# Expert weights in transfers of 1 MB for two neighbouring slots, with one semaphore a pair, in place of transfers of 512 KB

## The chip, the core and the metric

One core of a Trainium2 chip. The metric is the device time of one execution, in microseconds (us). The core has five engines with a program each: TensorE (PE, matmuls), VectorE (DVE), ScalarE (ACT), GpSimd (POOL) and SyncE (SP), which here only issues transfers. They meet at semaphores. Transfers of all queues run on the core's 16 DMA engines.

## What is computed

A decoder layer over 2048 tokens of width 1024: a mixer of gated linear attention and retention heads, then a mixture of experts in which each token goes to 4 of 32 experts. The change touches the mixture alone:

```python
logits = (hf @ w_router + b_router).astype(jnp.float32)
top_val, top_idx = lax.top_k(logits, TOP_K)          # 4 of 32
weights = jax.nn.softmax(top_val, axis=-1)
...                                                  # tokens sorted by expert: xs, group_sizes
gu = lax.ragged_dot(xs, w_gu, group_sizes) + b_gu[sorted_e]      # 1024 -> 2 x 1024
gate, up = jnp.split(gu, 2, axis=-1)
gate = jnp.minimum(gate, 7.0); up = jnp.clip(up, -7.0, 7.0)
act = (up + 1.0) * (gate * jax.nn.sigmoid(1.702 * gate))
out = lax.ragged_dot(act, w_down, group_sizes) + b_down[sorted_e]
y = zeros.at[tok].add(out * weights[order][:, None])
```

All of it in float32. An expert's weights are 12 MB.

## The kernel before

The layer runs in phases: modulation, projection, mixer, then `phase_tokens` (output projection, router, and from about 1227 us on the experts), then a final norm. The experts are the greater part of the time.

**Groups.** The tokens of an expert are cut into tiles of 128. Up to four tiles of one expert form a group, and a group is one turn of a loop that every engine runs over at most `NG` groups; the number of tiles `G.T` is read from a table at run time. Each group needs all of its expert's weights once, whether it has one tile or four.

**Chunks and pieces.** A group goes through six column chunks of 512 columns: c = 0 (gate) and 1 (up) make the first half of the activations, c = 2 and 3 the second half, c = 4 and 5 are w_down. A chunk of weights, 1024 x 512, is cut along its rows into four pieces of 256 rows, 512 KB each: piece n = 4 c + j, 24 pieces a group. A piece is two of the eight row blocks (`SK = 2`) that TensorE multiplies by.

**The way of a piece.**

1. SP issues its load into `raw`, a ring of `RAW = 8` slots in SBUF (slot n mod 8), once `lo_done` says that VectorE has finished with the piece that was there eight pieces ago (L1774, L1775). A group's turn on SP's queue loads its own pieces 8 to 23 and the next group's 0 to 7, after the bias load (L1778, 1 MB written, `b_gu` broadcast).
2. ScalarE waits for the landing and for TensorE to have finished with the old contents of this part of `whi` (two chunk buffers, seen in the trace as `weights_first` for even and `weights_split` for odd chunks), then copies the rounded high part (L1860, `hi_done`).
3. VectorE subtracts it from `raw`: the low part `wlo` (L1953, `lo_done`).
4. TensorE makes three matmuls for each row block and tile (`split_product`, L116 to L118): high x high, high x low, low x high. It waits for each piece's `lo_done` at the chunk's first tile.

**The order around it.** ScalarE and VectorE take everything in program order. VectorE's program for a group is, for c = 0 to 3: the low parts of the four pieces of chunk c + 1, then for each tile the results of chunk c (`gate_bias`, L1976, for even c; `up_times_gate`, L1987, L1991, L1993, for odd c). ScalarE's is:

```python
for n in range(4 * PIECES, 4 * PIECES + PIECES // 2):       # pieces 16, 17
    weights_hi(g, n, G.chunks_before(3))
for t in range(GT):
    with act.If(G.T > t):
        gate(1, t)
for n in range(4 * PIECES + PIECES // 2, 5 * PIECES + PIECES // 2):   # 18 to 21
    weights_hi(g, n, G.chunks_before(n // PIECES - 1))
activations_hi(1, 0)
```

In chunk 4 TensorE does the first four row blocks, then needs the second half of the activations: it transposes them (L2082) when `act_done` of L1993 has come, ScalarE and VectorE split them (L1882, L2010), and TensorE goes on.

**Other traffic.** GpSimd's queue fetches the rows of the next group's tokens (L1801, one indirect transfer of 512 KB a tile) once the present group's rows are transposed, and adds results to `y_rows` in DRAM (L1838, an accumulating scatter for each tile and each of chunks 4 and 5).

The first eight pieces of all are loaded earlier, in the router's phase (L1321), and the change leaves them.

Of the kernel before, what the change touches and what calls it, by code (L numbers as in the profile page):

```python
# [54 lines left out]
PIECES = 4  # L55
SK = KD // PIECES
RAW = 2 * PIECES
# [96 lines left out]
def pieces_of(raw):  # L154

    return raw[:].rearrange("p a s n -> p (a s) n").rearrange("p (r s) n -> p r s n", s=SK)


def expert_piece(A, expert, n):

    c, rows = n // PIECES, slice(n % PIECES * SK, (n % PIECES + 1) * SK)
    w, col = (A["w_gu"], (c % 2) * D + (c // 2) * N) if c < 4 else (A["w_down"], (c - 4) * N)
    return w.rearrange("o e (s p) n -> p (o e) s n", p=P)[:, bass.ds(expert, 1), rows, col:col + N]

# [1060 lines left out]
def routing_programs(nc, k, A, keep):  # L1225
# [56 lines left out]
    def sync(sp):  # L1282
# [37 lines left out]
        for n in range(RAW):  # L1320
            sp.dma_start(raw[:, n], expert_piece(A, 0, n)).then_inc(first_in, 16)  # L1321
# [343 lines left out]
def expert_programs(nc, k, A, keep):  # L1665
# [5 lines left out]
    NCH, NGU = 6, 4  # L1671
    raw = pieces_of(keep["raw"])
# [23 lines left out]
    rows_left, LEFT = keep["rows_left"], 5  # L1696
    y_out = [y_out0, y_out1]
    mm_piece = [k.sem(f"mm_piece{j}") for j in range(PIECES - 1)] + [mm_done]
    raw_in = [k.sem(f"raw_in{s}") for s in range(RAW)]
    gu_b = A["b_gu"].rearrange("o e n -> (o e) n")  # L1700
    MOST_GATE = SIG * LIMIT / (1.0 + np.exp(-SIG * LIMIT))

# [14 lines left out]
    def field(eng, g, f, most):  # L1717
        return eng.value_load(table[0:1, bass.ds(g * FIELDS + f, 1)], min_val=0, max_val=most)

    def load_word(eng, g):  # L1720

        return eng.value_load(word[0:1, bass.ds(g, 1)], min_val=0, max_val=WORD - 1)

    def tiles_in(w):
        return w & 7
# [31 lines left out]
    def sync(sp):  # L1757
        sp.wait_ge(rows_left, LEFT)
        sp.sem_inc(hi_done, PIECES)
        sp.sem_inc(lo_done, RAW + PIECES)  # L1760
        sp.sem_inc(read_done, 1)
        sp.wait_ge(rows_in, 16)
        sp.dma_start(g2[:], keep["mods"][:, 3]).then_inc(g2_in, 16)
        sp.wait_ge(word_set, 1)
        sp.wait_ge(rows_in, tiles_in(load_word(sp, 0)) * 16)
        sp.sem_inc(wait_carrier, 1)
        count = field(sp, 0, COUNT, NG)
        with sp.Fori(0, NG) as g:
            with sp.If(count > g):
                G = Group(sp, g)  # L1770
                expert = field(sp, g, EXPERT, E - 1)

                def load(n, of):
                    sp.wait_ge(lo_done, G.pieces(n - RAW + 1))  # L1774
                    sp.dma_start(raw[:, n % RAW], expert_piece(A, of, n % (PIECES * NCH))).then_inc(raw_in[n % RAW], 16)  # L1775

                sp.wait_ge(act_done, G.before * 2 + 1)
                sp.dma_start(bias[:], gu_b[bass.ds(expert, 1), :].rearrange("o n -> (o n)").partition_broadcast(P)  # L1778
                             ).then_inc(bias_in, 16)
                for n in range(RAW, PIECES * NCH):  # L1780
                    load(n, expert)
                next_expert = field(sp, g + 1, EXPERT, E - 1)
                with sp.If(G.nT > 0):
                    for n in range(PIECES * NCH, PIECES * NCH + RAW):
                        load(n, next_expert)
                sp.nop()

# [57 lines left out]
    def scalar(act):  # L1845
# [8 lines left out]

        def weights_hi(g, n, freed):

            act.wait_ge(raw_in[n % RAW], (g * (PIECES * NCH // RAW) + n // RAW + 1) * 16)
            c, j = n // PIECES, n % PIECES
            act.wait_ge(mm_piece[j], freed)
            nc.scalar.copy(whi[c % 2][:, j * SK:(j + 1) * SK], raw[:, n % RAW]).then_inc(hi_done, 1)  # L1860
# [14 lines left out]
        with act.Fori(0, NG) as g:  # L1875
            with act.If(count > g):
                G = Group(act, g)
# [19 lines left out]
                for n in range(PIECES, 2 * PIECES + PIECES // 2):  # L1897
                    if n % 2 == 0 and n // 2 - 1 < GT:
                        own_rows_hi(n // 2 - 1)
                    weights_hi(g, n, G.chunks_before(n // PIECES - 1))  # L1900
# [6 lines left out]
                for n in range(2 * PIECES + PIECES // 2, 4 * PIECES):  # L1907
                    weights_hi(g, n, G.chunks_before(n // PIECES - 1))
# [3 lines left out]
                for n in range(4 * PIECES, 4 * PIECES + PIECES // 2):  # L1912
                    weights_hi(g, n, G.chunks_before(3))
# [155 lines left out]
    def tensor(pe):  # L2069
# [22 lines left out]
        with pe.Fori(0, NG) as g:  # L2092
            with pe.If(count > g):
# [55 lines left out]
                pe.nop()  # L2149

    return sync, gpsimd, scalar, vector, tensor


def phase_tokens(nc, k, A, keep):
# [5 lines left out]
    with ExitStack() as ctx:  # L2160
        kr = Kit(nc, ctx, "rou")
        route = routing_programs(nc, kr, A, keep)
    k.signals += kr.signals
    expert = expert_programs(nc, k, A, keep)

    with nc.Block() as block:
# [151 lines left out]
```

## Time and profile before

| | us |
|---|---|
| median of 3 runs | 4119.27 (4119.03 to 4123.2) |
| the profiled execution, by its own time | 4121.83 |
| its span, first to last instruction | 4120.1 |
| TensorE busy | 3904.0 (95%) |
| VectorE busy | 2352.0 (57%) |
| ScalarE busy | 1530.1 (37%) |
| GpSimd busy | 567.1 (14%) |
| DMA, mean over the span | 185 GB/s |

The mean granted TensorE clock is 0.976 of full speed. A row of a group of instructions gives its line, engine and operation, what it writes and reads, its count, then busy us and mean ns of one, then the idle time of the engine ahead of it and what ended most of it. In timelines the first two numbers are start and length in us, a bracket at the end is the idle time ahead. Busy shares are means over stages that have different limits.

### The profile page before, as it was taken

What the parts mean: (1) busy time and instruction counts of PE and PEld (TensorE: products, weight loads), DVE (VectorE), ACT (ScalarE), POOL (GpSimd) and SP (SyncE); (2) the same over time, 40 slices, a digit from 0 to 9 for tenths busy, and PEclk for the clock granted to TensorE, in tenths of its full rate; (3) what the DMA queues carried; (4) which work ended last, traced back from release to release, by engine and by line L of the source; (5) the groups of instructions that cost most, each with busy time, mean ns of one, the idle gap of its engine ahead of it and who ended that gap; (6) DMA issues with size and microseconds to landing.
All of it is one profiled execution on the core that took longest, in us unless ns stands there. A gap on an engine that the chain in (4) does not pass through costs nothing. (4 is left out here: it accounts for less than half of the span.)

```text
span 4120.1 us, 64304 instructions
## 1 busy us (share of the span) xinstructions
PE 3904.0 (95%) x18356; PEld 3205.4 (78%) x18357; DVE 2352.0 (57%) x3725; ACT 1530.1 (37%) x2258; POOL 567.1 (14%) x600
## 2 busy tenths in 40 slices
PE   7999999898979999999999999999999999999993
PEld 4888788787868878878778888878888788888782
DVE  5263342795765764554675666586565656444742
ACT  3222321662223542342453444364343434322532
POOL 1110110111221111101110201111110211111102
PEclk9999999899989999999999999999999999999997
DMA  6442441764345774565684777597575856544826
GB/s 240 156 133 87 156 142 57 251 208 153 133 143 186 244 266 122 153 221 137 201 280 165 222 241 229 151 344 226 167 222 177 258 166 220 163 122 114 268 96 188
DMA packets 347524, 763.09 MB, mean 185 GB/s; under 512 B 29849, under 2 KB 29906, under 8 KB 342818
## 3 DMA queue, kind: packets, MB, share of 16 engines
q1 hardware_dynamic: 289138, 600.04, 42.3%
q0 software_dynamic: 55120, 151.68, 15.0%
q10 hardware_dynamic: 3200, 10.53, 0.6%
q8 instruction: 37, 0.61, 0.1%
q14 instruction: 29, 0.24, 0.0%
HBM read 653.81 MB, written 108.33 MB: 185 GB/s over the span
## 5 line engine op out<-in xcount | busy, mean ns | idle before, releaser
L1860 ACT CAST weights_split<-weights_raw 128x1024 fp32r<-128x1024 f32 x420 | 431.4, 1054 | 536.3 <-PE tok_bank_acc L118 487.2
L116 PE MATMUL tok_bank_acc<-weights_first,weights_split 128*128 128x512 f32 x1264 | 506.2, 401 | 11.4 <-DVE weights_first L1953 9.3
L1953 DVE TENSOR_TENSOR weights_split<-weights_raw,weights_split 128x1024 fp32r<-128x1024 f32 x420 | 490.7, 1220 | 22.0 <-ACT weights_split L1860 13.0
L116 PE MATMUL tok_bank_acc<-weights_split 128*128 128x512 f32 x1264 | 498.4, 394 | 0.8 <-DVE weights_split L1953 0.8
L1953 DVE TENSOR_TENSOR weights_first<-weights_raw,weights_first 128x1024 fp32r<-128x1024 f32 x416 | 483.8, 1219 | 20.7 <-ACT weights_first L1860 18.8
L117 PE MATMUL tok_bank_acc<-weights_split 128*128 128x512 f32 x1264 | 495.6, 392 | 0.0
L118 PE MATMUL tok_bank_acc<-weights_split 128*128 128x512 f32 x1264 | 495.4, 392 | 0.0
L118 PE MATMUL tok_bank_acc<-weights_first,weights_split 128*128 128x512 f32 x1264 | 494.3, 391 | 0.0
L117 PE MATMUL tok_bank_acc<-weights_first,weights_split 128*128 128x512 f32 x1264 | 493.7, 391 | 0.0
L1838 POOL DMA_INDIRECT y_rows<-tok_act_row,tok_token x123 | 199.6, 1622 | 2130.3 <-DVE tok_act_row L2022 2080.7
L1860 ACT CAST weights_first<-weights_raw 128x1024 fp32r<-128x1024 f32 x416 | 425.5, 1050 | 168.8 <-PE tok_bank_acc L118 125.9
L116 PE MATMUL pro_bank_acc<-pro_w_hi,pro_h_hi 128*128 128x512 f32 x896 | 356.0, 397 | 2.3 <-DVE pro_h_lo L590 2.0
L117 PE MATMUL pro_bank_acc<-pro_w_lo,pro_h_hi 128*128 128x512 f32 x896 | 351.4, 392 | 0.0
L118 PE MATMUL pro_bank_acc<-pro_w_hi,pro_h_lo 128*128 128x512 f32 x896 | 351.0, 392 | 0.0
L2022 DVE SCALAR_TENSOR_TENSOR tok_act_row<-tok_bank_acc,tok_share,tok_g 128x512 f32<-128x512 f32 x123 | 92.2, 749 | 362.6 <-PE tok_bank_acc L118 362.6
L1987 DVE SCALAR_TENSOR_TENSOR tok_gate_up<-tok_bank_acc,tok_bias 128x512 f32<-128x512 f32 x158 | 109.0, 690 | 332.2 <-PE tok_bank_acc L118 331.6
L116 PEld LDWEIGHTS tok_bank_acc<-weights_first,weights_split 128*128 128x128 f32 x1264 | 238.1, 188 | 62.2 <-issue 12.1
L116 PEld LDWEIGHTS tok_bank_acc<-weights_split 128*128 128x128 f32 x1264 | 239.6, 190 | 51.2 <-DVE weights_split L1953 1.7
L118 PEld LDWEIGHTS tok_bank_acc<-weights_split 128*128 128x128 f32 x1264 | 239.5, 189 | 50.9
L117 PEld LDWEIGHTS tok_bank_acc<-weights_split 128*128 128x128 f32 x1264 | 239.5, 189 | 49.5
L118 PEld LDWEIGHTS tok_bank_acc<-weights_first,weights_split 128*128 128x128 f32 x1264 | 237.8, 188 | 51.0
L117 PEld LDWEIGHTS tok_bank_acc<-weights_first,weights_split 128*128 128x128 f32 x1264 | 238.6, 189 | 44.9
(327 smaller groups left out, 6594.1 us busy)
## 6 DMA issues: line engine op xcount, KB each, us to landing
weights_raw<-in_w_gu SPq DMA_DIRECT2D x560, 512.0 KB
weights_raw<-in_w_down SPq DMA_DIRECT2D x280, 512.0 KB
tok_bias<-in_b_gu SPq DMA_DIRECT2D x35, 1024.0 KB
early_w_raw<-in_w_in POOLq DMA_DIRECT2D x14, 2048.0 KB, 11.1
proj<-pro_stage SPq DMA_DIRECT2D x112, 256.0 KB, 2.0
pro_w_ada<-in_w_ada POOLq DMA_DIRECT2D x64, 256.0 KB, 3.5
mix_late<-proj SPq DMA_DIRECT2D x48, 256.0 KB, 3.7
mod_w_ada<-in_w_ada SPq DMA_DIRECT2D x8, 1024.0 KB, 16.0
```

Source lines behind the costliest of these rows:

```text
L116: nc.tensor.matmul(out, act_hi, w_hi, start=first, stop=False)
L117: nc.tensor.matmul(out, act_hi, w_lo, start=False, stop=False)
L118: return nc.tensor.matmul(out, act_lo, w_hi, start=False, stop=last)
L1838: pool.indirect_dma_start(out=keep["y"][c - NGU], out_offset=bass.IndirectOffsetOnAxis(ap=token[:, t:t + 1], axis=0), in_=weighted_at(c, t ...
L1860: nc.scalar.copy(whi[c % 2][:, j * SK:(j + 1) * SK], raw[:, n % RAW]).then_inc(hi_done, 1)
L1953: nc.vector.tensor_tensor(wlo[c % 2][:, rows], raw[:, n % RAW], whi[c % 2][:, rows], ALU.subtract).then_inc(lo_done, 1)
L1987: nc.vector.scalar_tensor_tensor(out=gu[:, u], in0=acc[:, bank(c, t)], scalar=1.0, in1=bias[:, column(c):column(c) + N], op0=ALU.add, op1= ...
L2022: nc.vector.scalar_tensor_tensor(out=weighted_at(c, t), in0=acc[:, bank(c, t)], scalar=share[:, t:t + 1], in1=g2[:, cols], op0=ALU.mult, o ...
```

## The change

A load now fills two neighbouring slots, n and n + 1 for even n, with 1 MB: four row blocks of the same chunk instead of two. It waits until both slots are free, that is for the low part of the second. The two pieces of a pair are counted by one semaphore, which reaches its next multiple of 16 when the whole pair has landed; ScalarE waits for that before it takes either piece. The casts, the low parts and the matmuls stay as they are, piece by piece. There are 12 weight loads a group instead of 24.

```diff
-def expert_piece(A, expert, n):
+def expert_piece(A, expert, n, pieces=1):
 
-    c, rows = n // PIECES, slice(n % PIECES * SK, (n % PIECES + 1) * SK)
+    c, rows = n // PIECES, slice(n % PIECES * SK, (n % PIECES + pieces) * SK)
...
-    raw_in = [k.sem(f"raw_in{s}") for s in range(RAW)]
+    PAIR = 2
+    raw_in = [k.sem(f"raw_in{s}") for s in range(RAW // PAIR)]
...
                 def load(n, of):
-                    sp.wait_ge(lo_done, G.pieces(n - RAW + 1))
-                    sp.dma_start(raw[:, n % RAW], expert_piece(A, of, n % (PIECES * NCH))).then_inc(raw_in[n % RAW], 16)
+                    sp.wait_ge(lo_done, G.pieces(n + PAIR - RAW))
+                    slots = raw[:, n % RAW:n % RAW + PAIR].rearrange("p r s n -> p (r s) n")
+                    sp.dma_start(slots, expert_piece(A, of, n % (PIECES * NCH), PAIR)
+                                 ).then_inc(raw_in[n % RAW // PAIR], 16)
...
-                for n in range(RAW, PIECES * NCH):
+                for n in range(RAW, PIECES * NCH, PAIR):
                     load(n, expert)
                 next_expert = field(sp, g + 1, EXPERT, E - 1)
                 with sp.If(G.nT > 0):
-                    for n in range(PIECES * NCH, PIECES * NCH + RAW):
+                    for n in range(PIECES * NCH, PIECES * NCH + RAW, PAIR):
                         load(n, next_expert)
...
-            act.wait_ge(raw_in[n % RAW], (g * (PIECES * NCH // RAW) + n // RAW + 1) * 16)
+            act.wait_ge(raw_in[n % RAW // PAIR], (g * (PIECES * NCH // RAW) + n // RAW + 1) * 16)
```

## Rows read from the trace of the kernel before

**Rows 1.** The page (groups: count | busy us, mean ns | idle before).

```profile
PE 3904.0 (95%) x18356; PEld 3205.4 (78%) x18357; DVE 2352.0 (57%) x3725; ACT 1530.1 (37%) x2258; POOL 567.1 (14%) x600
...
L1953 DVE TENSOR_TENSOR weights_split<-weights_raw,weights_split 128x1024 fp32r<-128x1024 f32 x420 | 490.7, 1220 | 22.0 <-ACT weights_split L1860 13.0
...
L1987 DVE SCALAR_TENSOR_TENSOR tok_gate_up<-tok_bank_acc,tok_bias 128x512 f32<-128x512 f32 x158 | 109.0, 690 | 332.2 <-PE tok_bank_acc L118 331.6
...
tok_bias<-in_b_gu SPq DMA_DIRECT2D x35, 1024.0 KB
```

**Rows 2.** Windows of groups: PE, PEld, DVE, ACT, POOL busy; PEclk; DMA; GB/s.

```profile
2027.90:2065.20 37.30, 35.16 (x161) 28.38 (x159) 34.35 (x37) 24.23 (x27) 7.50 (x7) 1.00 0.92 314
2135.00:2175.30 40.30, 36.73 (x162) 29.78 (x160) 34.75 (x37) 24.25 (x27) 9.27 (x9) 0.96 0.96 327
...
2669.30:2706.50 37.20, 35.26 (x161) 28.45 (x160) 34.24 (x37) 25.91 (x29) 4.92 (x6) 1.00 0.89 296
...
sum 396.90, PE 359.55 PEld 287.07 DVE 348.52 ACT 249.00 POOL 80.03; mean PE 35.96 PEld 28.71 DVE 34.85 ACT 24.90 POOL 8.00
...
2065.20:2135.00 69.80, 69.43 (x320) 57.32 (x321) 46.91 (x54) 33.93 (x39) 8.04 (x8) 1.00 0.80 261
...
2175.30:2317.80 142.50, 140.25 (x641) 115.61 (x641) 64.65 (x82) 40.65 (x51) 14.27 (x12) 0.99 0.48 139
```

**Rows 3.** The tile weights_raw: what ended its engines' idle time (us, times).

```profile
  PE tok_bank_acc L118: 613.1, 324
  DMA weights_raw<-in_w_gu: 75.7, 56
...
  DMA weights_raw<-in_w_down: 13.8, 39
```

**Rows 4.** The waits of the whole span (us in total, times, longest).

```profile
PE tok_bank_ta L2082 <- DVE tok_act_row L1993: 36.5, 24, 3.9
```

**Rows 5.** The timeline of VectorE in the one-tile group from 2027.9 us.

```profile
2047.56 4.62 DVE L1953 TENSOR_TENSOR weights_first<-weights_raw,weights_first 128x1024 fp32r<-128x1024 f32 x4
2052.09 0.68 DVE L1987 SCALAR_TENSOR_TENSOR tok_gate_up<-tok_bank_acc,tok_bias 128x512 f32<-128x512 f32 x1
```

**Rows 6.** The timeline of ScalarE in the same group.

```profile
2049.54 1.05 ACT L1860 CAST weights_first<-weights_raw 128x1024 fp32r<-128x1024 f32 x1 [0.19 <-DMA weights_raw<-in_w_down]
```

**Rows 7.** The timeline of ScalarE in the one-tile group from 2135.0 us.

```profile
2149.53 1.05 ACT L1860 CAST weights_split<-weights_raw 128x1024 fp32r<-128x1024 f32 x1 [2.31 <-DMA weights_raw<-in_w_gu]
2153.29 1.05 ACT L1860 CAST weights_split<-weights_raw 128x1024 fp32r<-128x1024 f32 x1 [2.71 <-DMA weights_raw<-in_w_gu]
...
2159.85 1.06 ACT L1860 CAST weights_first<-weights_raw 128x1024 fp32r<-128x1024 f32 x1 [0.19 <-DMA weights_raw<-in_w_down]
```

**Rows 8.** The timeline of VectorE in that later group.

```profile
2159.69 2.48 DVE L1953 TENSOR_TENSOR weights_first<-weights_raw,weights_first 128x1024 fp32r<-128x1024 f32 x2 [0.25 <-ACT weights_first L1860]
```

**Rows 9.** The timeline of TensorE in that later group.

```profile
2164.01 0.66 PE L2082 MATMUL tok_bank_ta<-keep_const,tok_act_row 128*128 128x128 f32 x4 [2.08 <-DVE tok_act_row L1993]
```

**Rows 10.** The timeline of SP's queue in the group from 2027.9 us (issues only).

```profile
2031.39 3.78 SPq L1775 DMA_DIRECT2D weights_raw<-in_w_gu  x4
```

**Rows 11.** Windows around an issue, and of stretches in which transfers queue.

```profile
2031.40:2032.40 1.00, 1.00 (x7) 0.81 (x6) 1.00 (x2) 0.48 (x1) 0.24 (x1) 1.00 0.88 68
...
2027.60:2031.40 3.80, 3.80 (x18) 3.15 (x17) 2.15 (x3) 2.88 (x4) 1.56 (x1) 1.00 0.21 38
1519.90:1521.00 1.10, 1.10 (x6) 0.91 (x6) 1.10 (x2) 1.10 (x2) 0.00 (x0) 1.00 0.05 17
...
6.00:20.00 14.00, 11.76 (x21) 5.05 (x22) 2.31 (x7) 0.00 (x0) 0.00 (x0) 1.00 1.04 390
2722.00:2742.00 20.00, 15.11 (x68) 11.15 (x69) 16.11 (x18) 14.02 (x17) 0.01 (x1) 1.00 1.04 391
```

**Rows 12.** Windows: after a wait, and the four-tile group that kept its clock.

```profile
2166.00:2170.00 4.00, 4.00 (x16) 3.30 (x15) 4.00 (x6) 3.47 (x5) 0.00 (x0) 0.75 1.03 373
...
3663.00:3803.80 140.80, 138.55 (x641) 114.42 (x641) 63.12 (x80) 37.51 (x48) 15.20 (x13) 1.00 0.43 119
```

## The prediction, made before the changed kernel had run

> **What bounds the kernel now.** I read the page first. TensorE is busy for 3904.0 of 4120.1 us, so what a change is worth depends on where TensorE still waits [rows 1]. The expert phase (from about 1227 to 4055 us) is 35 groups: 35 bias loads, and 158 gate results, two a tile, hence 79 tiles of 128 tokens [rows 1]. The names in the matmuls' rows change with each column chunk, which gives each group's start; counting matmuls between starts gives ten groups of one tile, twelve of two, seven of three and six of four (10 + 24 + 21 + 24 = 79).
>
> Then the windows by group. A group of two tiles takes 69.8 us with TensorE busy for 69.43, one of four 142.5 with 140.25 busy, and its DMA engines are at 0.80 and 0.48: TensorE bounds these, and weights come early [rows 2]. A one-tile group is another matter. The ten take 396.9 us together, 39.7 each; the fastest takes 37.2, and TensorE is busy for 35.2 to 36.7 of the three shown [rows 2]. DMA is at 0.89 to 0.96 there, and the two engines that split the weights are nearly full: VectorE is busy for 34.35 of 37.3 us [rows 2]. The excess of the ten over 37.2 us is 396.9 - 372 = 25 us. That is about all the time in which the weight stream costs anything.
>
> Next, who waits for weights. ScalarE's casts (L1860) waited for a landing 95 times, 89.5 us in all, against 324 waits for TensorE to release a buffer [rows 3]. TensorE waits at the activation transposes (L2082) for VectorE's L1993, 36.5 us in 24 waits [rows 4]. The timeline of a one-tile group shows how the two are joined. VectorE's program puts the low parts of pieces 16 to 19 ahead of up_times_gate; L1987 starts at 2052.09, when that run of four ends [rows 5]. Piece 19's cast starts at 2049.54, right after a wait for its landing [rows 6]. In a later group the same holds with less slack: cast 19 at 2159.85 [rows 7], the last two low parts end at 2159.69 + 2.48 = 2162.17 [rows 8], and the transposes start at 2164.01 after 2.08 us of idle TensorE [rows 9]. So the chain that ends a one-tile group is: piece 19 lands, cast, low part, up times gate, transposes, second half of chunk 4.
>
> **The change, part by part.**
>
> *Fewer, larger transfers.* 840 issues become 420. An issue costs SP about 0.37 us, but they follow each other at (3.78 - 0.37)/3 = 1.14 us, which is VectorE's pace of freeing slots [rows 10]. SP is waiting, so the saved issues are worth 0. What would hide their cost is that wait.
>
> *Rate of the stream.* The startup loads of w_ada have just the new size and row length: 1024 KB, 2 KB rows. In their stretch the engines moved 390 GB/s; with 512 KB pieces queued behind each other they move 391 [rows 11]. Both are at a full share (1.04). I take 0 for the rate; the ends kept for it are 0 and the 25 us above.
> By the Trainium skill, DMA: Bandwidth & Descriptors, section Rules for kernel authors, a DMA should be at least 1 MiB for the most bandwidth, and its fit is 2.0 us + bytes/436e3. By that fit alone 512 KB costs 3.2 us and 1 MB 4.4, so a stream of transfers one after another would speed up by nearly a third; the trace doesn't agree for a queued stream, where 512 KB at 391 GB/s is 1.34 us [rows 11]. The sum by that rule is the faster rival below.
>
> *A landing counts only when both pieces are there.* Piece 18's cast now waits for what was piece 19's landing. From there the serial work is one cast (1.05) [rows 6], then two low parts, the second started 1.13 us after the first: a low part is 1.22 us long by its row on the page, and four take 4.62 when nothing is between them, (4.62 - 1.22)/3 = 1.13 [rows 1, 5]. So piece 19's low part ends 1.05 + 1.13 + 1.22 = 3.4 us after the landing. Before, it took 2047.56 + 4.62 - 2049.54 = 2.6 us in the first group (VectorE was still on 16 to 18) [rows 5, 6] and 2162.17 - 2159.85 = 2.3 in the later one [rows 7, 8]. The delay is 0.8 and 1.1 us. I worked the same subtraction through all ten: eight lie at 0.8 to 1.2 us, and in two, where piece 19 had waited in ScalarE's or VectorE's queue after it landed, it is about 0.1. Eight times 1.0 plus two times 0.1 is 8.2 us. Everything behind it is in series with TensorE: later groups with more tiles are bound by TensorE and give nothing back.
> Pieces 14 and 15 add to it only where they land late: in the later group casts start at 2149.53 and 2153.29 [rows 7], so the pair makes piece 14 wait 3.8 us longer and TensorE stall in chunk 3 by some 1.6 us. But that stall lies ahead of the same join at L2082 and is not added to the 1.1; the later of the two sets the end.
>
> *A pair is issued only when its second slot is free.* That is 1.13 us later for the first piece. Where transfers are queued it costs 0. It bites where the queue had run dry, ahead of piece 12 of a one-tile group: DMA is at 0.21 until the issue at 2031.39 [rows 10, 11]. But the scatter of the last results then has DMA at 0.88 in the next us, at 68 GB/s, so not with these pieces [rows 11]; and a lone piece reaches the engines only about 1 us after its issue: DMA is at 0.05 in the 1.1 us from 1519.9, where one had just been issued into an idle queue [rows 11]. So of the 1.13 us I take 0.4 as lost, ends 0 and 1.13. Ten groups: 4 us, ends 0 and 11.
>
> *The clock.* TensorE waits more in one-tile groups, right where it already waits. After the 2.08 us wait the granted clock fell from 2.4 to 1.2 GHz for a few us in that group (mean 0.75 over the next four) [rows 9, 12], and once in each of five of the six four-tile groups: 142.5 us at clock 0.99 against 140.8 at 1.00 where it stayed [rows 2, 12]. A dip costs 1.7 us. Eight one-tile groups kept the full clock; of these I take two to lose it, 3.4 us, ends 0 and 8 x 1.7 = 14.
>
> *The bias load, the wait on lo_done, the semaphores.* The last pair of a round waits for the same low part as the last piece did, so the bias behind it on SP's queue is issued as before; four fewer semaphores cost nothing. The order on ScalarE is as before, but gate(1, 0) and the transposes' copies are queued behind casts that wait for pairs: they are late by no more than the casts are, already counted.
>
> Sum: 8.2 + 4 + 3.4 = 15.6 us. The profiled execution took 4121.83 us by its own time for a span of 4120.1, 2.6 us (0.06%) above the median of 4119.27, so I put the sum on the median: 4134.9 us, +0.38%.
>
> **The rivals.** Within 0.2% (8.2 us), about what a measurement of this kernel can tell from no change, counts as the same.
>
> *Absorbed.* The first of a pair is late, yet ScalarE and VectorE catch up before the join. For it: ScalarE is busy for only 24.2 of 37.3 us [rows 2]. Against it: the join needs the pair's second low part, and 3.4 us of serial work is a floor. If three of the eight groups have 0.5 us of unseen slack, and neither the late issue nor the clock costs anything: +4 us or so, 4123 us.
>
> *A faster stream.* One mechanism, in one place: pieces 12 to 19 of one-tile groups land sooner, since 1 MB transfers are more efficient. It wins once eight pieces arrive 1.0 + 0.4 us sooner than now, 13% of their 8 x 1.35 us. In full it could give back the 25 us of excess: 4094 us. The two rates of 390 and 391 GB/s speak against it [rows 11]. The skill's rule above is this rival.
>
> *More expensive.* The late issue costs its full 1.13 us and every one-tile group gets its clock dip: 8.2 + 11 + 14 = 33 us, 4152 us. Against it: the scatter that covers the start, and eight groups that wait at L2082 now and keep their clock.
>
> **How the numbers follow.** The sum's mechanism 0.62; absorbed 0.25; faster stream 0.06; more expensive 0.07. Slower by over 0.2%: 0.62 less 0.02, for the mechanism's low end (8.2 + 0 + 0), plus 0.07 = 0.67. Same: 0.25 + 0.02 = 0.27. Faster: 0.06. The low end of the range, 4119, leaves the faster stream out; the high end, 4146, takes in all eight dips (8.2 + 4 + 14 = 26 us) or the full late issue (8.2 + 11 + 3.4 = 23), not both.
>
> **What would show it.** After the change: one-tile groups 1 to 3 us longer each, groups of more tiles as they are; the idle time before L2082 above 36.5 us by some 10, with L1987 starting about 3.4 us after a landing in each one-tile group; 391 GB/s as before in queued stretches; more stretches at half clock at the ends of one-tile groups. The prediction is wrong if DMA moves more than 400 GB/s in those stretches, if the two casts of a pair don't start back to back after a wait for DMA, or if groups of two and more tiles change.

## The result, and the profile after

The change makes the kernel slower, by a little. Over 20 runs of each kernel the medians are 4119.98 us before (4115.53 to 4123.2) and 4129.34 us after (4121.49 to 4135.67). The ratio is 1.0022 with a 95% interval of 1.0015 to 1.0029: 9.1 us, between 6 and 12. The forecast was 4134.9 us, and the line that it drew between "slower" and "the same", 8.2 us, lies within that interval. The profiled execution took 4131.05 us by its own time.

The page of after: the span, the engines, and the two rows of weight transfers, to be read against [rows 1].

```profile
span 4129.1 us, 62636 instructions
...
PE 3901.0 (94%) x18356; PEld 3201.7 (78%) x18357; DVE 2349.3 (57%) x3725; ACT 1527.3 (37%) x2258; POOL 570.6 (14%) x600
...
weights_raw<-in_w_gu SPq DMA_DIRECT2D x276, 1024.0 KB
...
weights_raw<-in_w_down SPq DMA_DIRECT2D x140, 1024.0 KB
```

The span is 9.0 us longer (4129.1 against 4120.1). TensorE has the same matmuls and is busy 3 us less, part of it because its clock was at half for less time, so it waits 12 us more. Windows of after, by group, with the columns of [rows 2]: three one-tile groups and the sum over all ten, then a four-tile group.

```profile
2028.30:2068.00 39.70, 35.80 (x161) 28.27 (x159) 34.38 (x37) 24.09 (x27) 7.49 (x7) 1.00 0.85 290
2137.80:2179.40 41.60, 35.73 (x161) 28.23 (x159) 34.25 (x37) 24.08 (x27) 9.24 (x9) 1.00 0.92 312
...
2674.80:2712.30 37.50, 35.20 (x162) 28.39 (x160) 34.30 (x37) 25.50 (x29) 4.91 (x6) 1.00 0.85 293
...
sum 409.70, PE 362.36 PEld 286.53 DVE 347.37 ACT 246.33 POOL 82.70; mean PE 36.24 PEld 28.65 DVE 34.74 ACT 24.63 POOL 8.27
...
2179.40:2321.90 142.50, 140.21 (x640) 115.69 (x641) 64.80 (x82) 40.66 (x51) 14.27 (x12) 0.99 0.46 140
```

The ten one-tile groups take 409.5 to 409.7 us against 396.9 [rows 2], 12.6 us more; the group that took 37.2 us takes 37.5. The ten differ: by first matmuls, six grew by 1.4 to 2.8 us, three by 0 to 0.8, and one, which had run 6.8 us at half clock before and 3.4 after, shrank by 1.6. Sums over the other sizes, worked out from group to group: two tiles 836.1 before and 836.0 after, three tiles 742.5 and 743.2, four tiles 852.3 and 848.8. The four-tile groups have nothing to do with the change: each has one wait of TensorE of some 2 us, and the granted clock fell to half behind it in fewer of them this time (17 us at half clock before, 10 after). Start and tail together come to -0.6 us. So 12.6 + 0.7 - 3.5 - 0.6 = 9.2 us, which is the growth of the span but for rounding. The 12.6 us are the change, and the gain of 3.5 us in four-tile groups is scatter of the clock that happened to fall on its side.

Queued stretches, the columns as above, to be read against the last two of [rows 11].

```profile
6.00:20.00 14.00, 12.44 (x25) 5.34 (x26) 3.96 (x9) 0.00 (x0) 0.30 (x1) 1.00 1.04 392
2726.00:2746.00 20.00, 14.86 (x69) 11.01 (x67) 15.87 (x19) 11.82 (x14) 0.61 (x2) 1.00 1.04 392
```

392 GB/s against 390 and 391: the larger transfer is not faster once transfers queue. Landing to landing in one-tile groups, pieces 20 to 23 come at 1.355 us per 512 KB in both kernels.

Waits of TensorE in the expert phase of after (us in total, times, longest).

```profile
PE tok_bank_ta L2085 <- DVE tok_act_row L1996: 34.7, 25, 2.1
...
PE tok_bank_acc L116 <- DVE weights_split L1956: 12.7, 7, 2.9
PE tok_bank_acc L116 <- DVE weights_first L1956: 12.6, 14, 2.4
```

And the wait on low parts of odd chunks in the same stretch of before.

```profile
PE tok_bank_acc L116 <- DVE weights_split L1953: 0.8, 1, 0.8
```

The wait ahead of the transposes did not grow (34.7 us; 36.5 in [rows 4]). What grew is the wait for low parts of odd chunks, 0.8 to 12.7 us, seven times, each up to 2.9 us. `weights_split` is the buffer of the odd chunks, and by the count of matmuls ahead of them all seven waits lie in chunk 3 of a one-tile group, pieces 12 to 15. The loss shows one chunk earlier than I had put it. The timelines of the group from 2137.8 us, the later group of [rows 7 to 9], show how: first ScalarE,

```profile
2157.23 1.99 ACT L1863 CAST weights_split<-weights_raw 128x1024 fp32r<-128x1024 f32 x2 [5.78 <-DMA weights_raw<-in_w_gu]
2159.99 2.00 ACT L1863 CAST weights_first<-weights_raw 128x1024 fp32r<-128x1024 f32 x2 [0.28 <-DMA weights_raw<-in_w_down]
2162.55 2.00 ACT L1863 CAST weights_first<-weights_raw 128x1024 fp32r<-128x1024 f32 x2
```

then VectorE,

```profile
2158.30 2.36 DVE L1956 TENSOR_TENSOR weights_split<-weights_raw,weights_split 128x1024 fp32r<-128x1024 f32 x2 [4.15 <-ACT weights_split L1863]
2161.78 4.62 DVE L1956 TENSOR_TENSOR weights_first<-weights_raw,weights_first 128x1024 fp32r<-128x1024 f32 x4
2166.32 0.68 DVE L1990 SCALAR_TENSOR_TENSOR tok_gate_up<-tok_bank_acc,tok_bias 128x512 f32<-128x512 f32 x1
```

and TensorE.

```profile
2159.59 0.50 PE L116 MATMUL tok_bank_acc<-weights_split 128*128 128x512 f32 x1 [2.16 <-DVE weights_split L1956]
...
2168.24 0.66 PE L2085 MATMUL tok_bank_ta<-keep_const,tok_act_row 128*128 128x128 f32 x4 [1.58 <-DVE tok_act_row L1996]
```

Casts 14 and 15 run back to back, after 5.78 us of waiting for their pair. Both low parts end at 2160.66, the low part of the activations and gate_bias of chunk 2 follow, and from 2161.78 on VectorE works through 16 to 19 without a gap. Pieces 18 and 19 landed at 2162.53 by their semaphore, and their casts began 0.02 us later. When VectorE reaches each of the two, its cast has been done for some 0.5 us. So up_times_gate at 2166.32 is timed by the landing of pieces 14 and 15, not by 18 and 19. TensorE's old wait of 2.08 us [rows 9] has split into one of 2.16 us in chunk 3 and one of 1.58 at the transposes.

### The profile page after: what moved, and what is told of

Its sections match the earlier page's. It is cut to its first block and busy times, and to the rows that moved or that the text cites. A ratio compares the mean times of both kernels' runs of the same rounds, so it can differ in the third digit from the quotient of the medians.

```text
span 4129.1 us, 62636 instructions
## 1 busy us (share of the span) xinstructions
PE 3901.0 (94%) x18356; PEld 3201.7 (78%) x18357; DVE 2349.3 (57%) x3725; ACT 1527.3 (37%) x2258; POOL 570.6 (14%) x600
## 5 line engine op out<-in xcount | busy, mean ns | idle before, releaser
L116 PE MATMUL tok_bank_acc<-weights_split 128*128 128x512 f32 x1264 | 498.0, 394 | 12.9 <-DVE weights_split L1956 12.7
L116 PEld LDWEIGHTS tok_bank_acc<-weights_split 128*128 128x128 f32 x1264 | 239.0, 189 | 65.2 <-DVE weights_split L1956 12.5
L116 PEld LDWEIGHTS tok_bank_acc<-weights_first,weights_split 128*128 128x128 f32 x1264 | 238.2, 188 | 59.6 <-issue 11.9
L118 PEld LDWEIGHTS tok_bank_acc<-weights_first,weights_split 128*128 128x128 f32 x1264 | 237.8, 188 | 51.0
L116 PE MATMUL tok_bank_acc<-weights_first,tok_a_hi 128*128 128x512 f32 x632 | 258.3, 409 | 16.8 <-DVE tok_a_lo L2013 9.8
```

The costliest lines, as they stand in the source:

```text
L116: nc.tensor.matmul(out, act_hi, w_hi, start=first, stop=False)
L118: return nc.tensor.matmul(out, act_lo, w_hi, start=False, stop=last)
```

## The experiments

Eleven changed kernels, two of them twice, were timed beside the kernel before in four batches; a ratio is to the runs of before in the same batch. Most verdicts below rest on a table of means over the ten one-tile groups: the landing of a piece and the end of a low part, counted from the group's first matmul, and the length of all ten together. The columns are worked out from the traces, a landing being the last count that the piece's semaphore got from the transfer.

| kernel | lands 15 | lands 17 | lands 19 | low 15 ends | low 17 ends | low 19 ends | ten groups |
|---|---|---|---|---|---|---|---|
| before | 17.90 | 21.18 | 23.89 | 20.44 | 24.20 | 26.60 | 397.0 |
| after | 18.50 | 21.42 | 24.13 | 21.97 | 25.57 | 27.87 | 409.5 |
| after_again | 18.47 | 21.38 | 24.09 | 21.94 | 25.55 | 27.85 | 409.1 |
| pair_sem | 18.10 | 21.66 | 24.36 | 21.59 | 25.67 | 28.04 | 411.4 |
| late_issue | 18.65 | 21.65 | 24.35 | 21.08 | 24.66 | 26.98 | 400.6 |
| both_512 | 18.68 | 21.76 | 24.47 | 22.14 | 25.77 | 28.13 | 412.0 |
| both_again | 18.83 | 21.92 | 24.63 | 22.30 | 25.96 | 28.30 | 414.3 |
| quad | 18.99 | 25.14 | 25.14 | 25.08 | 28.96 | 31.29 | 457.3 |
| single_18_19 | 18.46 | 21.37 | 24.08 | 21.95 | 25.57 | 27.85 | 409.0 |
| single_12_19 | 17.97 | 21.23 | 23.94 | 20.43 | 24.15 | 26.58 | 396.7 |
| single_14_17 | 18.15 | 21.25 | 23.96 | 20.73 | 24.38 | 27.48 | 408.7 |
| single_12_13 | 18.16 | 21.16 | 23.87 | 21.66 | 25.29 | 27.62 | 406.8 |
| gate_first | 18.21 | 21.56 | 24.25 | 20.66 | 24.45 | 28.80 | 392.3 |
| pair_gate_first | 18.49 | 21.41 | 24.12 | 21.95 | 25.56 | 29.68 | 401.0 |

### The change taken apart, at 512 KB

**pair_sem**: transfers of 512 KB, each issued as before; only the semaphore is shared by two neighbours, and ScalarE waits for both.

```diff
-    raw_in = [k.sem(f"raw_in{s}") for s in range(RAW)]
+    raw_in = [k.sem(f"raw_in{s}") for s in range(RAW // 2)]
...
-                    ... .then_inc(raw_in[n % RAW], 16)
+                    ... .then_inc(raw_in[n % RAW // 2], 16)
...
-            act.sem_inc(s, 16)
+            act.sem_inc(s, 32)
...
-            act.wait_ge(raw_in[n % RAW], (g * (PIECES * NCH // RAW) + n // RAW + 1) * 16)
+            act.wait_ge(raw_in[n % RAW // 2], (g * (PIECES * NCH // RAW) + n // RAW + 1) * 32)
```

> Transfers of 512 KB, each issued as soon as its own slot is free, as before; only the semaphore is shared by the pair, so that ScalarE takes neither piece until both are there. Theory A (the wait for both pieces is the main cost): most of the change's 9 us is here, +6 to +10 us over the kernel before; the one-tile groups grow by 0.8 to 1.2 us each. Theory B (the later issue of the pair is the main cost): under +3 us. Theory C (the size of 1 MB itself is the cost, through a longer issue or a slower landing): 0 us.

Measured: 4128.05 us, ratio 1.0020 (1.0011 to 1.0029), 11 runs. The shared semaphore alone, without any larger transfer, costs 8.4 us of the 9.4 by medians. Its one-tile groups grew by 1.44 us each, more than the 0.8 to 1.2 expected and more than in the change (411.4 us in all). That is what its table row says: low part 19 ends 1.44 us later than before. The 24 us at half clock in these groups, against 10 in before and after, don't show in their length.

**late_issue**: transfers of 512 KB with a semaphore each, but the first of a pair is issued only when both slots are free.

```diff
-                    sp.wait_ge(lo_done, G.pieces(n - RAW + 1))
+                    sp.wait_ge(lo_done, G.pieces(n - n % 2 + 2 - RAW))
```

> Transfers of 512 KB with a semaphore each, as before, but the first of a pair is issued only when the second slot is free too. Theory A: +1 to +4 us, since in one-tile groups the queue runs dry only ahead of piece 12 and the scatter keeps the engines busy meanwhile. Theory B: +6 us or more. Theory C: 0 us.

Measured: 4123.2 us, ratio 1.0008 (0.9999 to 1.0017), 11 runs: 3.5 us by medians, 3.3 by the ratio, with an interval that reaches zero. Its ten groups took 3.6 us more in the profiled execution, so the few us are likely; this run alone doesn't show them.

**both_512**: both edits together; the kernel after in all but the size of a transfer. 

> The shared semaphore and the later issue together, with two transfers of 512 KB in place of one of 1 MB: the change without its size. Theories A and B: +9 us, the same as the change within 3 us, because the rate of a queued stream was the same 390 GB/s for both sizes. Theory C: at least 5 us below the change. If 1 MB gives something back that the change's total hides, this is slower than the change, by +12 us or more over the kernel before.

Measured: 4134.72 us, ratio 1.0035 (1.0022 to 1.0049), 5 runs. The two edits together cost more than the change itself (4129.34), and more than their single costs added up (8.4 + 3.5), though here the intervals leave room for a plain sum. So 1 MB gives something back. It is not the rate, which is equal. The issues of the group at 2028 us show a part of it: in both_512 (issues only; the first number is when the first of them began, the second lasts to the end of the last)

```profile
2031.19 0.93 SPq L1775 DMA_DIRECT2D weights_raw<-in_w_gu  x2
```

and in the same group of after

```profile
2032.96 2.64 SPq L1777 DMA_DIRECT2D weights_raw<-in_w_gu  x2
```

In both_512 these are the two issues of one pair, 0.93 - 0.37 = 0.56 us from one to the next; in after they are two whole pairs, each with one issue. With a shared wait the pair is complete when the second piece is, and the table has pieces 15 to 19 landing 0.2 to 0.35 us later in both_512 than in after. That the spacing of the issues is the reason is argued from this and not tested by itself.

**quad**: the kernel after with `PAIR = 4`: 2 MB a transfer, a whole chunk, and one semaphore for it. 

> The change taken one step on: 2 MB for four neighbouring slots, one semaphore for four, two transfers in flight. Theory A: piece 19's low part comes at least four casts and one low part after the landing of four pieces, about 5.7 us in place of 3.4, and the issue is 3.4 us late, so each one-tile group grows by another 4 to 6 us and the kernel is 45 to 70 us slower than before, with groups of two and more tiles nearly as they were. Rival (larger transfers are more efficient and the pair was just too small a step): less than the 9 us of the pair, or faster than before.

Measured: 4176.1 us, ratio 1.0139 (1.0124 to 1.0155), 4 runs: 56.4 us slower. Its one-tile groups:

```profile
sum 457.40, PE 379.43 PEld 300.66 DVE 348.67 ACT 242.61 POOL 78.46; mean PE 37.94 PEld 30.07 DVE 34.87 ACT 24.26 POOL 7.85
```

60 us more than before for the same work of VectorE. Low part 15 ends 4.6 us later than before, low part 19 4.7 us; 61 us of these groups ran at half clock. The dose goes the way the wait says and against the way that a more efficient transfer would say.

### Which pair costs?

The next kernels are the kernel after, with some pairs of a group issued as two transfers of 512 KB with a semaphore each. If the join at pieces 18 and 19 sets the end, as I had forecast, then 18 and 19 alone should give most of it back. Not shown in the cut: ScalarE waits for the odd piece on its own semaphore.

```diff
+    SINGLE = (18,)
+    odd_in = [k.sem(f"odd_in{s}") for s in range(RAW // PAIR)]
...
+                    if n % (PIECES * NCH) in SINGLE:
+                        for m in (n, n + 1):
+                            sp.wait_ge(lo_done, G.pieces(m - RAW + 1))
+                            sp.dma_start(raw[:, m % RAW], expert_piece(A, of, m % (PIECES * NCH))
+                                         ).then_inc((odd_in if m % 2 else raw_in)[m % RAW // PAIR], 16)
+                        return
```

**single_18_19**: as shown. 

> The change, with pieces 18 and 19 of each group loaded as two transfers of 512 KB, each with a semaphore of its own and issued when its own slot is free; all other pieces stay in pairs of 1 MB. Theory A (the cost is that piece 18's cast waits for piece 19, ahead of the join at the activation transposes): about 1.0 us of each one-tile group is gone, so the kernel is within 0 to +4 us of before, 5 to 9 us below the change. Rival (the stalls of chunk 3, on pieces 12 to 17, set the end by themselves): +7 us or more, as the change.

Measured: 4128.15 us, ratio 1.0019 (1.0010 to 1.0028), 11 runs. It gave back 0.3 us by the ratio, nothing that can be told. Its ScalarE and VectorE in the group from about 2028 us:

```profile
2049.37 2.00 ACT L1876 CAST weights_first<-weights_raw 128x1024 fp32r<-128x1024 f32 x2 [0.37 <-DMA weights_raw<-in_w_down]
2051.81 1.98 ACT L1876 CAST weights_first<-weights_raw 128x1024 fp32r<-128x1024 f32 x2
```

```profile
2051.09 4.62 DVE L1969 TENSOR_TENSOR weights_first<-weights_raw,weights_first 128x1024 fp32r<-128x1024 f32 x4
2055.62 0.69 DVE L2003 SCALAR_TENSOR_TENSOR tok_gate_up<-tok_bank_acc,tok_bias 128x512 f32<-128x512 f32 x1
```

Piece 18 now has a semaphore of its own, and its cast could start when it lands; but VectorE runs 16 to 19 back to back, and 4.62 us after it began it is done, whenever 18 was cast. My place for the cost was wrong.

**single_12_19**: `SINGLE = (12, 14, 16, 18)`. 

> The same with pieces 12 to 19 loaded singly: the cost of the late issue ahead of piece 12 goes too. Theory A: -1 to +2 us against before. Rival (pairs cost wherever they stand, pieces 0 to 11 and 20 to 23 too): +4 us or more.

Measured: 4118.7 us, ratio 0.9995 (0.9986 to 1.0004), 11 runs: all of the loss is gone, though 8 of the 12 transfers a group are still of 1 MB. Every landing and low part of the table is back where it was within 0.1 us, the ten groups within 0.3. The cost lies in pieces 12 to 19; the other pairs cost nothing that can be seen.

**single_14_17**: `SINGLE = (14, 16)`. 

> The change with pieces 14 to 17 loaded singly, and 12/13, 18/19 and all others in pairs. The run with 18 and 19 single kept the whole cost, with VectorE's low part of 17 late by 1.4 us and the two after it back to back, so the theory is revised. Theory D (VectorE's queue carries the delay: a pair anywhere in 14 to 19 makes its last low part end 3.4 us after the landing at best, and those behind wait): the pair 18/19 alone still costs what the landing of 19 plus 3.4 us exceeds the old end by, 0.3 to 0.8 us a one-tile group, +3 to +8 us. Theory E (only pairs 14 to 17 matter, through chunk 3's stall): 0 to +2 us.

Measured: 4129.28 us, ratio 1.0028 (1.0017 to 1.0039), 7 runs. This too gave nothing back, which neither theory had: 3 to 8 us over before by the one, 0 to 2 by the other, 9.9 measured. But the delay sits elsewhere: low part 17 ends at 24.38, nearly as before, and low part 19 at 27.48, 3.5 us after piece 19 landed. The group from about 2028 us, ScalarE, VectorE and TensorE:

```profile
2048.67 2.00 ACT L1876 CAST weights_first<-weights_raw 128x1024 fp32r<-128x1024 f32 x2 [1.12 <-DMA weights_raw<-in_w_down]
```

```profile
2046.67 2.35 DVE L1969 TENSOR_TENSOR weights_first<-weights_raw,weights_first 128x1024 fp32r<-128x1024 f32 x2
2049.75 2.36 DVE L1969 TENSOR_TENSOR weights_first<-weights_raw,weights_first 128x1024 fp32r<-128x1024 f32 x2 [0.73 <-ACT weights_first L1876]
2052.03 0.68 DVE L2003 SCALAR_TENSOR_TENSOR tok_gate_up<-tok_bank_acc,tok_bias 128x512 f32<-128x512 f32 x1
```

```profile
2053.96 0.66 PE L2098 MATMUL tok_bank_ta<-keep_const,tok_act_row 128*128 128x128 f32 x4 [2.40 <-DVE tok_act_row L2009]
```

Here is the chain of the prediction as it was drawn: cast at 2048.67, low parts until 2052.11, 3.44 us (3.4 forecast). TensorE's wait at the join is 2.40 us here, and one-tile groups of this kernel hold 27 us at half clock, one of them

```profile
2135.00:2177.50 42.50, 37.89 (x162) 30.89 (x162) 35.35 (x38) 24.28 (x27) 9.27 (x9) 0.92 0.92 313
```

at a mean of 0.92. Its low part 19 ends 0.88 us later than before, 8.8 us for ten groups, and the ten took 11.7 us more. The clock may be the other 2.9 us, but that is not shown: in nine of the other ten kernels and repeats with VectorE's old order the ten groups grew by ten times the lateness of low part 19 within 0.5 us, pair_sem with its 24 us at half clock among them. Only quad, with 61 us, is off too, by 13 us.

**single_12_13**: `SINGLE = (12,)`: the pair whose issue meets a queue that has run dry. 

> The change with pieces 12 and 13 alone loaded singly, where the queue had run dry. What it gains on the change is the price of the late issue on the dry queue: 2 to 4 us by the run with the late issue alone (+3.3 us), so +5 to +8 us over before. If the late issue costs nothing beside the pairing: +9 us as the change.

Measured: 4124.6 us, ratio 1.0013 (1.0004 to 1.0022), 11 runs: 5.4 us above before by the ratio, 3.7 to 4.7 below after. Everything behind lands 0.25 to 0.35 us sooner than in after, and the ten groups are 2.7 us shorter. This is the late issue, measured from the other side. The traces of before and after show why it is so little. In eight of the ten groups the last weights have landed, or do within 0.4 us, when piece 12 is issued. The issue comes 1.0 to 1.2 us later after the change, but its first bytes move 1.0 to 1.4 us after it and not 1.8 to 2.1. The scatter of GpSimd's queue begins at or after the issue in before, and 0.6 to 1.0 us ahead of it in after, so more of it is over. The first bytes are 0.33 us later on average, 2.7 us for the eight.

### The order of VectorE's work

**gate_first**: the kernel before; VectorE does the low parts of pieces 18 and 19 after the first tile's up_times_gate of chunk 3 instead of ahead of it.

```diff
-                    for n in range(PIECES):
+                    held = PIECES // 2 if c == NGU - 1 else 0
+                    for n in range(PIECES - held):
...
+                        if t == 0:
+                            for n in range(PIECES - held, PIECES):
+                                weights_lo(g, PIECES * (c + 1) + n)
```

> The kernel before with 512 KB transfers, and VectorE's order in chunk 3 changed alone: the low parts of pieces 18 and 19 come behind the first tile's up times gate, not ahead of it. Theory A says that this order is what ties the weight stream to the activation transposes in one-tile groups: up times gate can start some 2 us sooner, of which 0.8 to 1.6 us a group is left after VectorE's remaining work, -8 to -16 us. Rival (VectorE's total work sets the length of those groups, in whatever order): 0 us. Groups of more tiles: unchanged, or a few tenths of a us longer where pieces 18 and 19 now come late.

Measured: 4089.66 us, ratio 0.9929 (0.9915 to 0.9942), 5 runs: 31 us faster than before, the best of all versions. The sum over the ten one-tile groups, over the six four-tile groups, and the four-tile group from 2158.5 us:

```profile
sum 392.30, PE 356.99 PEld 283.33 DVE 348.21 ACT 250.70 POOL 83.19; mean PE 35.70 PEld 28.33 DVE 34.82 ACT 25.07 POOL 8.32
...
sum 830.50, PE 829.58 PEld 685.78 DVE 379.44 ACT 223.05 POOL 92.32; mean PE 138.26 PEld 114.30 DVE 63.24 ACT 37.17 POOL 15.39
...
2158.50:2297.20 138.70, 138.49 (x641) 114.56 (x642) 64.78 (x82) 40.66 (x51) 14.28 (x12) 1.00 0.49 143
```

I had expected 8 to 16 us, all of it in one-tile groups. They gave 4.7 us. Four-tile groups gave 21.7 (852.2 to 830.5), three-tile groups 6.7, two-tile groups nothing. There weights are early, and what TensorE waited for was VectorE's order of work alone. In the four-tile group of before, VectorE and TensorE:

```profile
2249.14 4.62 DVE L1953 TENSOR_TENSOR weights_first<-weights_raw,weights_first 128x1024 fp32r<-128x1024 f32 x4
2253.68 0.68 DVE L1987 SCALAR_TENSOR_TENSOR tok_gate_up<-tok_bank_acc,tok_bias 128x512 f32<-128x512 f32 x1
```

```profile
2255.69 0.65 PE L2082 MATMUL tok_bank_ta<-keep_const,tok_act_row 128*128 128x128 f32 x4 [2.07 <-DVE tok_act_row L1993]
```

and in the same group of gate_first:

```profile
2232.42 2.35 DVE L1953 TENSOR_TENSOR weights_first<-weights_raw,weights_first 128x1024 fp32r<-128x1024 f32 x2
2234.68 0.68 DVE L1987 SCALAR_TENSOR_TENSOR tok_gate_up<-tok_bank_acc,tok_bias 128x512 f32<-128x512 f32 x1
...
2236.47 2.35 DVE L1953 TENSOR_TENSOR weights_first<-weights_raw,weights_first 128x1024 fp32r<-128x1024 f32 x2
```

The wait of 2.07 us is gone, and with it the half clock that had followed it: in this group 142.5 us became 138.7. Waits of TensorE ahead of the transposes, in the expert phase of gate_first:

```profile
PE tok_bank_ta L2086 <- DVE weights_first L1953: 8.6, 10, 1.2
...
PE tok_bank_ta L2086 <- DVE tok_act_row L1993: 5.0, 2, 2.5
```

The waits for up_times_gate fell from 36.5 us in 24 waits [rows 4] to 5.0 in 2. In their place are ten waits for low parts, 8.6 us.

**pair_gate_first**: the same edit on the kernel after. 

> The changed kernel with the same new order of VectorE. Theory A: the wait for both of pieces 18 and 19 is no longer ahead of the transposes, so 15 to 20 us are gained against the change, and the distance to the same order with 512 KB transfers shrinks from 9 to 3 to 8 us: -10 to 0 us against before. Rival: it stays +9 us over before.

Measured: 4096.97 us, ratio 0.9945 (0.9931 to 0.9959), 5 runs: 24 us below before, where at most 10 were expected, because the gain in three- and four-tile groups had not been. Between the two kernels with the new order lie 7.3 us, against 9.4 between those with the old one. In one-tile groups the distance is 8.7 us (401.0 to 392.3); in three- and four-tile groups it is zero (735.8 and 830.6 in both). Though up_times_gate no longer waits for 18 and 19, most of the cost of the pairs is still there. Low part 17, now the last ahead of it, ends 1.11 us later (25.56 against 24.45), so pieces 14 to 17 seem to carry it through VectorE's queue; no run loads them singly in this order.

### Repeats

**after_again** and **both_again** are the kernels after and both_512 once more, in the batch of single_14_17 and single_12_13, to see how far a difference of a few us holds from one batch to another.

> The changed kernel again, to stand beside the next one on the same chip: +9 us over before.

> Again the change without its size (512 KB, shared semaphore, later issue), on the same chip as the change. If a transfer of 1 MB gives something back against two of 512 KB: 3 to 6 us slower than the change in this call, and one-tile groups longer by 2 to 3 us in all. If the first difference of 5 us was scatter: within 2 us of the change.

Measured: after_again 4128.94 us, ratio 1.0024 (1.0013 to 1.0036), 7 runs; both_again 4136.55 us, ratio 1.0041 (1.0027 to 1.0055), 5 runs. Both agree with their first measurement. The distance between them, 5.4 us the first time and 7.6 the second, is what 1 MB in place of two transfers of 512 KB gives back.

## Why the prediction was right, and where it was not

The direction, the mechanism and the stage were right: a landing that counts only when both pieces are there, in one-tile groups, with the stream's rate unchanged. The pair that it was priced at was the wrong one. The median of 4129.34 us lies 5.6 us below the forecast. By its steps:

- **Fewer, larger transfers: 0.** Nearly. In the pace of slots SP is waiting, as said. But where both slots are already free the second of two issues comes 0.56 us behind the first, and 1 MB saves that against pairs of 512 KB: 5.4 and 7.6 us in two batches. The one-tile groups show 2.5 and 5.2 us of it in the profiled executions; the rest of the distance between the medians is not accounted for. Against the kernel before it is no gain, since there the first piece doesn't wait for the second.
- **Rate: 0.** Held: 392 GB/s in both stretches, and 1.355 us per 512 KB in both kernels. By the Trainium skill, DMA: Bandwidth & Descriptors, section Bandwidth, transfers should be batched to at least 1 MiB for at least 75% of the peak. The trace doesn't bear it out as a reason to go from 512 KB to 1 MB here: 1 MB moves 392 GB/s and 512 KB 391 once queued, and 2 MB cost 56 us.
- **A landing counts only when both are there: 8.2 us.** The mechanism held: pair_sem, which has it alone, costs 8.4 us. Counted from the landing of 19, low part 19 ends 3.74 us after it in the changed kernel (27.87 - 24.13), 2.71 in before (26.60 - 23.89). That is 1.03 us a group, 10.3 us for ten. That it lies so near to 8.2 is luck in part, since the 8.2 was worked out for another chain, which happens to end within 0.3 us of the one that counted.
- **The failed step is the place.** "But that stall lies ahead of the same join at L2082 and is not added to the 1.1; the later of the two sets the end." The rule was sound and I then took the wrong one for the later. Two chains end at low part 19.
  - One starts at the landing of 19, and takes, where nothing holds it up, 2.34 us with a semaphore for each piece, 3.46 with one for the pair (3.4 forecast).
  - The other starts at the landing of 15: 2.33 us to the end of low part 15 with a semaphore of its own, 3.46 with the pair's, and from there 5.74 us of VectorE's work without a gap (activations, gate_bias, four low parts).

  In before, four of the ten groups have the 2.34 us and were timed by the landing of 19, and the other six have the 5.74 and were timed by VectorE's queue from 15 on. In after nine have the 5.74, and one has the 3.46. The mean of low part 19 in after is 27.87; by the landing of 19 alone it would be 24.13 + 3.46 = 27.6, so the chain from 15 is the later by some 0.3 us. Each chain alone is then enough for nearly the whole loss: single_18_19 shortens the one and wins nothing (5.74 in nine groups), single_14_17 the other and wins nothing (3.46 to 3.48 in nine), single_12_19 shortens both and wins all. The rows were in view: in [rows 5] the four low parts stand without a gap, and the 2.6 us of the first group against 2.3 of the later one meant that the landing of 19 was not what its end waited for.
- **Therefore L2082 was the wrong place to look.** I forecast that the wait ahead of the transposes would grow by 10 us; it went from 36.5 to 34.7. TensorE is held up in chunk 3 already, where its waits for low parts went from 0.8 to 12.7 us, and what is lost there is not lost again at the join.
- **A pair issued when its second slot is free: 4 us, ends 0 and 11.** Piece 19 lands 0.24 us later in after: 2.4 us for ten. single_12_13 gives 2.7 us in its ten groups and about 4 in its medians, late_issue 3.3 to 3.6. The value of 0.4 us a group stands, if a little high; the full 1.13 us is excluded.
- **The clock: 3.4 us.** 0 in this change: 10.2 us at half clock in one-tile groups before and after. Nor is it all at the join, where I had put it: two of the three stretches at half clock in after begin behind waits of 2.44 and 2.88 us in chunk 3, and the third behind one of 2.40 us in chunk 4 and one of 1.87 at the join. Groups whose waits were all 2.16 us or shorter kept the full clock. Why the amount did not grow is open: two executions with the same code, both_512 and both_again, hold 3.4 and 20.5 us at half clock, so one profile of each kernel can't tell a cause from scatter. The price of 1.7 us a stretch, taken from four-tile groups, was not seen in one-tile groups either: pair_sem has 14 us more at half clock there and no length beyond the lateness of low part 19.

Measured sum in the stage: 10.3 + 2.4 + 0 = 12.7 us against 12.5 to 12.6 in the windows and 15.6 forecast; the first two terms share out the 1.27 us by which low part 19 is late in each group. Of the signs that the prediction named, the two casts of a pair did start back to back, and those of 18 and 19 0.02 us after the landing in all ten groups; groups of more tiles changed only by their clock and by 0.7 us in the seven of three tiles. What lies between these 12.6 and the 9.4 us of the medians is, in the profiled pair, the 3.5 us that four-tile groups had from the clock; whether it is the same over 20 runs can't be seen, since only one execution of each has a profile.

Of the rivals, *absorbed* needed a slack at the join, which 5.74 us of work in VectorE's queue don't leave. *A faster stream* fell with quad and with the equal spacing of landings. *More expensive* needed the full late issue and the dips; neither came with pairs. Quad, at twice the size, lost 56 us and had 61 us at half clock.

## What to carry to other kernels

When one landing serves several consumers in sequence, the unit of transfer is also the unit of the first wait: in this queue, which already moves 390 GB/s, doubling it added nothing to the rate and delayed the first consumer by the landing of the second half. Before judging which arrival ends a stage, add up the work that the in-order engine still has ahead of it from each earlier arrival too; two chains that end within 0.3 us of each other have to be shortened together, and an experiment on one of them shows nothing. And look at what that engine does just ahead of the result that others wait for: moving two low parts behind it was worth 31 us, three times what the transfers cost.

## What the runs showed of the hardware

- Queued transfers of 512 KB and of 1 MB land at the same pace, 1.355 us per 512 KB, 391 and 392 GB/s.
- One issue of SP costs about 0.37 us, and two in a row come 0.56 us apart (both_512, both_again). With a wait for both, the later piece of a pair landed 0.2 to 0.5 us later than with one issue (both_512 and both_again against after and after_again).
- A single wait of TensorE of 2.07 us in an otherwise full four-tile group was followed by a stretch at 1.2 GHz in five of six groups of before and in three of six of after. The two costs separate: where the clock stayed at 2.4 GHz the group took 140.8 us [rows 12], with the wait gone it took 138.5 in gate_first, so the wait is 2.3 us; with the stretch at half clock it took 142.5 [rows 2], another 1.7. In after, waits of 2.16 and 1.58 us in one one-tile group left the clock at 2.4 GHz (1.00 in the window from 2137.8 us).
- From issue to the first bytes of piece 12 it took 1.8 to 2.1 us where a scatter of GpSimd's queue began at or after the issue (before), and 1.0 to 1.4 us where it had begun 0.6 to 1.0 us ahead of it (after), each in eight one-tile groups.
